# Decode values with the cached latents as the stationary operand, the last prompt values in three parts, rotary keys turned in pairs

## The chip, the cores and the metric

The kernel runs on the 8 cores of one Trainium2 chip as one program per core, without exchange between the cores. The metric is the device time of the slowest core in microseconds (us); the median of three runs of the kernel before is 872.64 us (871.75 to 872.95).

## What is computed

The reference is one inference step of a two-layer trunk. Layer 0 mixes tokens with multi-head latent attention, layer 1 with a short gated convolution, and both have a feed-forward part before and after the mixer. Each core takes 64 of the 512 prompt rows, two rows ahead of them, and one of the eight decode sequences. The part that the change touches is the attention of layer 0. For the decode row it is, cut to what matters:

```python
lat_all = concat([cache_latent[pages].reshape(2048, 256), ln])    # 2049 x 256
k  = mla_keys(lat_all, kr_all, w_uk, k_norm)                      # keys from latents and rotary keys
sc = einsum('qhd,khd->hqk', qs, k) * ATTN_SCALE
p  = softmax(sc, axis=-1)                                         # 8 heads x 2049
o_lat = einsum('hqk,kc->qhc', p, lat_all)                         # 8 heads x 256: the decode values
out = einsum('qhc,chd->qhd', o_lat, w_uv)
```

and for the prompt rows the same softmax over the 512 prompt keys, with the values kept in the 256-wide latent space and taken through `w_uv` behind that.

## The kernel before

The program is written by hand: each engine has its own list of instructions in the order of the code, and semaphores join them. There is no planner; the order on an engine is the order of the calls in `stage_B_pe`, `stage_B_act`, `stage_B_dve` and their helpers. Stage A is the first feed-forward part for all prompt rows, stage B the attention, stage C the rest of the trunk, which streams some 1 MB units of weights through 15 buffers (`load_units`, on the queue of SP).

**Keys.** The keys come in 21 tiles of 128 rows: 4 prompt tiles, one tile with the core's own rows and the decode row (tile `QT` = 4), and 16 cache pages. Each tile's latents are turned on TensorE (`turn_pe`, two transposes of 128x128 against `ident`), then ScalarE rounds them out of PSUM (`turn_act`) and VectorE keeps the rest (`turn_dve`); `keys_pe` makes the keys. For the five prompt-side tiles `turn_pe` also turns the 128x64 rotary key `kr[:, t, :]` with a third transpose (L1018), and `turn_act` copies it to `krT` (L1032). Cache tiles already turn their rotary keys in pairs, as one 128x128 block at every even page (L1020, L1034).

**Prompt values.** `values_pe(c, e, tiles)` (L1117) multiplies the latents of a key tile (stationary, 128x128, half `c` of the latent columns) with the softmax weights `sc` of the head group `e` (264 columns). There are four such sums of four tiles each; the last, `values_pe(1, 1)`, is cut in two halves.

**Decode values.** The decode softmax goes over several engines: VectorE finds the maximum per partition, TensorE turns it (L1314), VectorE reduces it and spreads it on a diagonal, TensorE sends it to all partitions (L1316), VectorE subtracts (L1614), ScalarE takes the exponential (L1481, `pd_made`). Then

```python
nc.tensor.matmul(ps[0:H, V_BANK, 0:CL], scd[:, t, :], rows, ...)          # L1322, t in 17 tiles
```

has the softmax weights `scd` (128x8) as the stationary operand and the 256 latent columns as the moving one, so that the result lies with the 8 heads on partitions. The sum of the weights is one more product (L1324). VectorE divides (L1631, L1632: `od`), TensorE turns the 8x256 result back in two transposes (L1328), and VectorE copies it into `oL` beside the prompt values (L1634). `wuv` then takes `oL` through the value weights (L1336, 16 products of 67 columns), behind it come the products with `w_o` (L1352). Three loads of stage C are held back until the values are done: `load_units` waits at L417 for `pvd_made` and at L420 for `pv_made`.

Of the kernel before, what the change touches and what calls it, by code (L numbers as in the profile page):

```python
# [26 lines left out]
ALU = mybir.AluOpType  # L27
# [4 lines left out]
P = 128  # L32
# [7 lines left out]
NQ = OWN + HALO  # L40
# [5 lines left out]
H = 8  # L46
NOPE = 128
ROPE = 64
# [5 lines left out]
CL = 256  # L54
KC = CL // P
# [3 lines left out]
PAGES = PAST // PAGE  # L59
# [22 lines left out]
QT = SEQ // P  # L82
# [101 lines left out]
class Chain:  # L184
# [5 lines left out]
    def link(self, ins):  # L190
        self.n += 1
        ins.then_inc(self.sem, 1)
        self.eng.wait_ge(self.sem, self.n)


def build(nc, a, out):
    ctx = ExitStack()
    with ctx:
        def sb(name, shape, dt=F32, scope=ctx):
            return scope.enter_context(nc.sbuf_tensor(name, shape, dt))  # L200

        def sem(name):
            return ctx.enter_context(nc.semaphore(name))

        ps = ctx.enter_context(nc.psum_tensor("ps", [P, 8, 512], F32))
# [4 lines left out]
        ident = sb("ident", [P, P])  # L210
        ones = sb("ones", [P, P])
# [51 lines left out]
        with ExitStack() as m:  # L263
# [7 lines left out]
            krT = sb("krT", [P, NT, P], F32, m)  # L271
# [5 lines left out]
            c_lat = sb("c_lat", [P, PAGES, CL], F32, m)  # L277
            lat = sb("lat", [P, NT, CL], F32, m)
            kr = sb("kr", [P, NT, ROPE], F32, m)
# [4 lines left out]
            with ExitStack() as r:  # L284
                sc = sb("sc", [P, QT, HQ], F32, r)
                mx = sb("mx", [P, HQ], F32, r)
# [8 lines left out]
            with ExitStack() as r:  # L295
                oL = sb("oL", [P, KC, H, R + 1], F32, r)
# [15 lines left out]
            scd = sb("scd", [P, PAGES + 1, H], F32, m)  # L312
            qss = sb("qss", [P, 4, H], F32, m)
            mred = sb("mred", [MB, 6], F32, m)
            dd = sb("dd", [P, 4, H], F32, m)
        with ExitStack() as m:
# [52 lines left out]
        kv_prod = sem("kv_prod")  # L369
        mxd_made, mxd_turned, dgd_made, bcd_made, scd_ready, pd_made = (  # L370
            sem("mxd_made"), sem("mxd_turned"), sem("dgd_made"), sem("bcd_made"), sem("scd_ready"), sem("pd_made"))
        psumd_made, pvd_made, od_made, od_turned = sem("psumd_made"), sem("pvd_made"), sem("od_made"), sem("od_turned")
        pv_made, oL_made, o_made, oT_hi_made, oT_made = (
            sem("pv_made"), sem("oL_made"), sem("o_made"), sem("oT_hi_made"), sem("oT_made"))
        x_turned, hf_made, hc_hi_made, hc_made = sem("x_turned"), sem("hf_made"), sem("hc_hi_made"), sem("hc_made")
# [95 lines left out]
        p, f = 0, 0  # L471
        for c, n in enumerate(CHUNKS):
# [8 lines left out]
            p, f = p + KD, f + n  # L481
# [466 lines left out]
        O_BANK = (0, 4)  # L948
        OUT_BANK = (2, 3)
        D_BANK = 7  # L950
        D_MX, D_BC = 0, P
        V_BANK = 3


# [6 lines left out]
        TURNS = KEYS  # L961
# [15 lines left out]
        def turned_to(i):  # L977

            kind, t = TURNS[i]
            if kind == "p":  # L980
                return latT_hi[:, t], latT_lo[:, t], krT[:, t, :]
            return ct_hi[:, ring(i)], ct_lo[:, ring(i)], ckT[:, t // 2 % 2, :]
# [17 lines left out]
        def turn_pe(pe, i):  # L1000

            kind, t = TURNS[i]
            b = TURN_BANK
            if i:
                pe.wait_ge(turn_made, i)
            else:
                pe.wait_ge(kv_made, b)
            if kind == "p":
                pe.wait_ge(lat_made, t + 1)
                pe.wait_ge(kr_made, 1)  # L1010
                rows, rot = lat[:, t], kr[:, t, :]
            else:
                pe.wait_ge(cache_in, 32)
                rows, rot = c_lat[:, t], c_kr[:, t // 2 * 2:t // 2 * 2 + 2, :].rearrange("p t c -> p (t c)")
            for c in range(KC):
                ins = nc.tensor.transpose(ps[:, b, c * P:(c + 1) * P], rows[:, c * P:(c + 1) * P], ident[:])
            if kind == "p":
                ins = nc.tensor.transpose(ps[0:ROPE, b, CL:CL + P], rot, ident[:])  # L1018
            elif t % 2 == 0:
                ins = nc.tensor.transpose(ps[:, b, CL:CL + P], rot, ident[:])  # L1020
            ins.then_inc(turned, 1)

        def turn_act(act, i):
            act.wait_ge(turned, i + 1)
            hi, lo, rot = turned_to(i)
            if TURNS[i][0] != "p" and ring_free(i):
                act.wait_ge(*ring_free(i))
            b = TURN_BANK
            if i == 0:
                act.wait_ge(zeros_made, 1)  # L1030
            if TURNS[i][0] == "p":
                nc.scalar.copy(rot[0:ROPE], ps[0:ROPE, b, CL:CL + P])  # L1032
            elif TURNS[i][1] % 2 == 0:
                nc.scalar.copy(rot, ps[:, b, CL:CL + P])  # L1034
            nc.scalar.copy(hi.rearrange("p c k -> p (c k)"), ps[:, b, 0:CL]).then_inc(turn_hi_made, 1)

# [61 lines left out]
        def packed(i, rows=P):  # L1098

            return ps[0:rows, QT_BANK[i // PACK], i % PACK * R:(i % PACK + 1) * R]  # L1100
# [12 lines left out]
        def values_pe(pe, c, e, tiles=range(QT)):  # L1113

            pe.wait_ge(p_made, e + 1)
            for i in tiles:
                mm = nc.tensor.matmul(ps[:, PV_BANK[2 * c + e], 0:HQ2], lat[:, i, c * P:(c + 1) * P],  # L1117
                                      sc[:, i, e * HQ2:(e + 1) * HQ2], start=i == 0, stop=i == QT - 1)
            return mm
# [119 lines left out]
        def stage_B_pe(pe):  # L1239
# [4 lines left out]
            for j in range(4):  # L1244
                pe.wait_ge(lo_made, DQ + j + 1)
                for i in range(2):
                    k = 2 * j + i
                    pe.wait_ge(own_made, k + 1)
                    mm = three(ps[:, CQ_BANK, :], ho_hi[:, k, :], ho_lo[:, k, :], *piece(DQ + j, i, QR), k == 0, k == KD - 1)
                mm.then_inc(piece_used, 1)  # L1250
                if j == 1:
                    pe.wait_ge(acc_made, 2 * (KD - 1))
                    pe.wait_ge(acc_own_made, 1)
                    for i in range(NT):
                        mm = nc.tensor.matmul(ps[:, 0, i:i + 1], acc[:, i * P:(i + 1) * P] if i < QT else acc_own[:],
                                              ones[:, 0:1], start=True, stop=True)
# [3 lines left out]
            for k in range(KD):  # L1260
                mm = nc.tensor.transpose(ps[0:R, X_BANK[k // 4], k % 4 * P:(k % 4 + 1) * P], x_own[:, k, :], ident[:])
            mm.then_inc(xrow_turned, 1)
            pe.wait_ge(cq_ready, 1)
            for k in range(KQ):
                mm = nc.tensor.transpose(ps[:, CQT_BANK, k * R:(k + 1) * R], cq[0:R, k * P:(k + 1) * P], ident[0:R, 0:R])
# [15 lines left out]
            for h in range(H):  # L1281
                o = H * NOPE + h * ROPE
                mm = nc.tensor.transpose(packed(H + h, ROPE), q_sb[0:R, o:o + ROPE], ident[0:R, 0:R])
# [8 lines left out]
            for c in range(KC):  # L1292
                for h in range(H):
                    mm = nc.tensor.matmul(packed(c * H + h), wukT[:, h, c * P:(c + 1) * P], qT_n[:, h, :], start=True, stop=True)
            mm = nc.tensor.matmul(ps[:, QT_BANK[2], BOTH:BOTH + H], twice[:],
                                  qT_r[0:ROPE, :, NQ], start=True, stop=True)
# [15 lines left out]
            values_pe(pe, 1, 0).then_inc(pv_made, 1)  # L1312
            pe.wait_ge(mxd_made, 1)
            nc.tensor.transpose(ps[0:H, D_BANK, D_MX:D_MX + P], dd[:, 0, :], ident[:]).then_inc(mxd_turned, 1)  # L1314
            pe.wait_ge(dgd_made, 1)
            nc.tensor.matmul(ps[:, D_BANK, D_BC:D_BC + H], ones[0:H, :], dd[0:H, 1, :], start=True, stop=True).then_inc(bcd_made, 1)  # L1316
            values_pe(pe, 1, 1, range(QT // 2))

            pe.wait_ge(pd_made, 1)
            for t in range(PAGES + 1):  # L1320
                rows = lat[:, QT, :] if t == 0 else c_lat[:, t - 1, :]
                nc.tensor.matmul(ps[0:H, V_BANK, 0:CL], scd[:, t, :], rows, start=t == 0, stop=t == PAGES)  # L1322
            pe.wait_ge(psumd_made, 1)
            nc.tensor.matmul(ps[0:H, V_BANK, CL:CL + 1], dd[:, 2, :], ones[:, 0:1], start=True, stop=True).then_inc(pvd_made, 1)  # L1324
            values_pe(pe, 1, 1, range(QT // 2, QT)).then_inc(pv_made, 1)
            pe.wait_ge(od_made, 1)
            for c in range(KC):
                mm = nc.tensor.transpose(ps[:, V_BANK, c * H:(c + 1) * H], od[:, c * P:(c + 1) * P], ident[0:H, 0:H])  # L1328
            mm.then_inc(od_turned, 1)

            pe.wait_ge(wuv_in, 16)
            for h in range(H):
                if h % HH == 0:
                    pe.wait_ge(oL_made, 3 + h // HH)
                for c in range(KC):
                    mm = nc.tensor.matmul(ps[:, O_BANK[h // HH], h % HH * R:(h % HH + 1) * R], wuv[:, c, h * VD:(h + 1) * VD],  # L1336
                                          oL[:, c, h, 0:R], start=c == 0, stop=c == KC - 1)
# [151 lines left out]
        both = rope_t[:].rearrange("p a c -> p (a c)")  # L1489
        psums, rden = both[:, 0:HQ], both[:, HQ:2 * HQ]  # L1490
        rope_sq = q_sq[:, 0:PAGES * ROPE]
        od = mx[0:H, 0:CL]

        def stage_B_dve(dve, step):
            link = step.link
# [68 lines left out]
            for i, n in packs(0, KC * H):  # L1564
                ins = nc.vector.tensor_tensor(ql[:, i:i + n, 0:R], pack(i, n), qh[:, i:i + n, 0:R], ALU.subtract)
# [54 lines left out]
            def keep_values(c, e):  # L1620
                return nc.vector.tensor_tensor(oL[:, c, e * HH:(e + 1) * HH, 0:NQ],
                                               ps[:, PV_BANK[2 * c + e], 0:HQ2].rearrange("p (h q) -> p h q", h=HH),
                                               rden[:, e * HQ2:(e + 1) * HQ2].rearrange("p (h q) -> p h q", h=HH), ALU.mult)
# [3 lines left out]
            keep_values(0, 1).then_inc(oL_made, 1)  # L1627
            dve.wait_ge(pv_made, 2)
            keep_values(1, 0).then_inc(oL_made, 1)
            dve.wait_ge(pvd_made, 1)  # L1630
            link(nc.vector.reciprocal(dd[0:H, 3, 1:2], ps[0:H, V_BANK, CL:CL + 1]))  # L1631
            nc.vector.tensor_scalar(od, ps[0:H, V_BANK, 0:CL], dd[0:H, 3, 1:2], None, ALU.mult).then_inc(od_made, 1)  # L1632
            dve.wait_ge(od_turned, 1)
            nc.vector.tensor_copy(oL[:, :, :, NQ], ps[:, V_BANK, 0:KC * H].rearrange("p (c h) -> p c h", c=KC)).then_inc(oL_made, 1)  # L1634
            dve.wait_ge(pv_made, 3)
            keep_values(1, 1).then_inc(oL_made, 1)
            for e in range(2):
# [643 lines left out]
```

## Time and profile before

| What | before |
|---|---|
| median of 3 runs | 872.64 us |
| the profiled execution | 871.38 us |
| its span on the slowest core (core 7) | 869.8 us |
| spans of the 8 cores | 866.8 to 869.8 us |
| TensorE busy on core 7 | 843.0 us (97%) |
| VectorE busy | 705.7 us (81%) |
| ScalarE busy | 528.2 us (61%) |

The profile is one execution. A span runs from the first to the last instruction of a core; the execution's own time is 1.6 us more. PE are TensorE's products, PEld its weight loads, DVE is VectorE, ACT ScalarE, SPq the queue of SP that issues the loads of weights. An fp32 product shows as two instructions on PE, here called passes. Products are pipelined, so the duration of one is longer than the distance to the next.

### The profile page before, as it was taken

How to read it: one execution, taken by the hardware profiler on the slowest of the kernel's cores; microseconds unless marked ns; L12 is line 12 of the kernel's file. 1: busy time of each engine (PE TensorE's matmuls, PEld its weight loads, DVE VectorE, ACT ScalarE, POOL GpSimd, SP SyncE). 2: the span in 40 equal slices, each digit the busy share in tenths (PEclk: the TensorE clock that was granted, in tenths of full speed). 3: DMA queues.
4: the chain of work that ended last, by engine and by line, in shares of the span. 5: the costliest groups of instructions: out<-in, count | busy, mean ns of one | idle time of the engine just before them, and what ended most of it. 6: DMA issues, size and time to landing. Idle time of an engine off the chain costs nothing.

```text
span 869.8 us, 16715 instructions; the slowest of 8 cores (866.8 to 869.8 us)
## 1 busy us (share of the span) xinstructions
PE 843.0 (97%) x5444; PEld 694.3 (80%) x5444; DVE 705.7 (81%) x816; ACT 528.2 (61%) x745; POOL 195.5 (22%) x188
## 2 busy tenths in 40 slices
PE   4999999999999999999999999999999999999998
PEld 4999999999999999997889966556755575555656
DVE  4888969969976776888466846998899988989896
ACT  5843553553553355566453426978797778878874
POOL 3554604605632450594000000000000000000000
PEclk9999999999999999999999999999999999999999
DMA  8422232232324224249523269999999999999991
GB/s 246 132 93 102 79 116 99 95 101 98 127 65 130 93 85 145 98 172 312 202 90 108 68 204 280 293 340 348 346 327 341 345 341 325 343 346 343 323 346 47
DMA packets 27887, 176.07 MB, mean 202 GB/s; under 512 B 4080, under 2 KB 4746, under 8 KB 8732
## 3 DMA queue, kind: packets, MB, share of 16 engines
q1 hardware_dynamic: 27084, 170.18, 58.9%
q0 software_dynamic: 720, 4.82, 1.8%
q8 instruction: 47, 0.77, 0.4%
q14 instruction: 36, 0.29, 0.1%
HBM read 174.63 MB, written 0.37 MB: 201 GB/s over the span
## 4 chain that ended last, share of the span: by engine, by line
PE 85%; DVE 4%; issue 4%; ACT 3%; DMA 1%; POOL 1%; SPq 0%; DVEq 0%; ACTq 0%; POOLq 0%
PE ps L494 17%; PE ps L1780 14%; PE ps L1352 10%; PE ps L503 7%; PE ps L1784 7%; PE ps L505 7%; PE ps L504 7%; PE ps L1064 5%; PE ps L1366 3%; DVE w_lo L459 2%; DMA raw<-in_stream 1%; PE ps L990 1%; PE ps L992 1%; PE ps L991 1%; PE ps L1117 1%
## 5 line engine op out<-in xcount | busy, mean ns | idle before, releaser
L459 DVE TENSOR_TENSOR w_lo<-raw,w_hi 128x1024 fp32r<-128x1024 f32 (+2 forms) x206 | 247.2, 1215 | 41.6 <-ACT w_hi L452 39.5
L452 ACT CAST w_hi<-raw 128x1024 fp32r<-128x1024 f32 (+2 forms) x206 | 188.8, 927 | 100.4 <-PE ps L494 42.4
L459 DVE TENSOR_TENSOR w_lo<-raw_c,w_hi 128x1024 fp32r<-128x1024 f32 x136 | 159.5, 1217 | 6.5 <-ACT w_hi L452 4.4
L452 ACT CAST w_hi<-raw_c 128x1024 fp32r<-128x1024 f32 x136 | 139.2, 1051 | 26.2 <-PE ps L1784 11.6
L1780 PE MATMUL ps<-w_hi,hc_hi 128*67 128x512 f32 (+1 forms) x336 | 125.9, 380 | 1.0 <-DVE w_lo L459 1.0
L1780 PE MATMUL ps<-w_lo,hc_hi 128*67 128x512 f32 (+1 forms) x336 | 124.8, 376 | 0.0
L1784 PE MATMUL ps<-w_hi,hc_lo 128*67 128x512 f32 (+1 forms) x336 | 97.0, 378 | 0.0
L505 PE MATMUL ps<-h_hi,w_lo 128*128 128x258 f32 x304 | 86.0, 283 | 0.0
L503 PE MATMUL ps<-h_hi,w_hi 128*128 128x258 f32 x304 | 85.9, 282 | 0.0
L504 PE MATMUL ps<-h_lo,w_hi 128*128 128x258 f32 x304 | 85.5, 281 | 0.0
L1780 PEld LDWEIGHTS ps<-w_hi,hc_hi 128*67 128x67 f32 x336 | 46.2, 138 | 29.3 <-issue 4.3
L494 PE MATMUL ps<-g_lo,w_hi 128*128 128x258 f32 x332 | 67.4, 284 | 0.0
L494 PE MATMUL ps<-g_hi,w_hi 128*128 128x258 f32 x332 | 67.1, 284 | 0.0
L494 PE MATMUL ps<-g_hi,w_lo 128*128 128x258 f32 x332 | 66.9, 283 | 0.0
L1784 PEld LDWEIGHTS ps<-w_hi,hc_lo 128*67 128x67 f32 x336 | 45.4, 137 | 26.8
L503 PE MATMUL ps<-mix_hi,w_hi 128*128 128x258 f32 x228 | 65.1, 286 | 1.7 <-DVE w_lo L459 1.0
L1780 PEld LDWEIGHTS ps<-w_lo,hc_hi 128*67 128x67 f32 x336 | 46.1, 137 | 24.7
L505 PE MATMUL ps<-mix_hi,w_lo 128*128 128x258 f32 x228 | 64.5, 283 | 0.0
L504 PE MATMUL ps<-mix_lo,w_hi 128*128 128x258 f32 x228 | 64.4, 282 | 0.0
L645 POOL TENSOR_TENSOR raw<-raw 128x512 f32<-128x512 f32 x19 | 30.1, 1583 | 144.4 <-DMA raw<-in_stream 72.3
L504 PEld LDWEIGHTS ps<-h_lo,w_hi 128*128 128x128 f32 x304 | 57.5, 189 | 0.0
L503 PEld LDWEIGHTS ps<-h_hi,w_hi 128*128 128x128 f32 x304 | 57.4, 189 | 0.0
(378 smaller groups left out, 1809.9 us busy)
## 6 DMA issues: line engine op xcount, KB each, us to landing
raw_c<-in_stream SPq DMA_DIRECT2D x68, 1024.0 KB, 19.1
raw<-in_stream SPq DMA_DIRECT2D x62, 1024.0 KB, 9.2
raw_k<-in_stream SPq DMA_DIRECT2D x8, 1024.0 KB, 19.3
raw_s<-in_stream SPq DMA_DIRECT2D x8, 1024.0 KB, 19.4
raw<-in_stream SPq DMA_DIRECT2D x14, 512.0 KB, 3.6
raw<-in_stream SPq DMA_DIRECT2D x10, 640.0 KB, 3.9
xT<-in_xT SPq DMA_DIRECT2D x4, 516.0 KB, 9.2
wukT<-in_w_ukT POOLq DMA_DIRECT2D x1, 1024.0 KB, 8.9
```

The source lines that it names most:

```text
L452: nc.scalar.copy(kept(q)[0], raw_piece(q)).then_inc(hi_made, 1)
L459: nc.vector.tensor_tensor(lo, raw_piece(q), hi, ALU.subtract).then_inc(lo_made, 1)
L494: mm = nc.tensor.matmul(ps[:, b0 + b, 0:HALF], x, y[:, b * HALF:(b + 1) * HALF], start=s, stop=e)
L503: nc.tensor.matmul(o, wh, mh(k), start=fresh and k == 0, stop=False, skip_group_check=not fresh)
L504: nc.tensor.matmul(o, wh, ml(k), start=False, stop=False, skip_group_check=not fresh)
L505: mm = nc.tensor.matmul(o, wl, mh(k), start=False, stop=k == KH - 1, skip_group_check=not fresh)
L645: nc.gpsimd.tensor_tensor(half_of(0, 1), g1, u1, ALU.add)
L1064: mm = nc.tensor.matmul(ps[:, b + i, 0:w], x[:, c, :], m[:, c, i * w:(i + 1) * w], start=s, stop=last)
L1352: mm = nc.tensor.matmul(ps[0:R, b, :], x, w[:, q % NW, i * 512:(i + 1) * 512], start=first, stop=False)
L1366: mm = nc.tensor.matmul(ps[0:R, b, :], x, w[:, q % NW, i * 512:(i + 1) * 512], start=False, stop=end)
L1780: nc.tensor.matmul(ps[0:R, bank, 0:w], hc_hi[:, k, :], m, start=start, stop=False)
L1784: mm = nc.tensor.matmul(ps[0:R, bank, 0:w], hc_lo[:, k, :], piece(q, k - ks[0], w)[0], start=False, stop=k == KD - 1)
```

## The change

It has three parts.

1. The decode values are computed turned. The latents (128x128 blocks, each half `c` of the columns of each of 17 tiles) become the stationary operand and the weights `scd` (8 columns) the moving one; the result is `ps[:, V_BANK, c*8:(c+1)*8]` with the latent columns on partitions, where `oL` wants it. The sum of the weights is taken with `ones` (128x128) as the stationary operand, so that it stands on every partition; VectorE takes its reciprocal and multiplies the values with it straight into `oL`. The division on 8 partitions, the two transposes back and the copy are gone, and with them the semaphores `od_made` and `od_turned`.
2. `values_pe(1, 1)` is cut in three: tiles 0 and 1 between the two small products of the decode softmax, tile 2 before the wait for the exponentials, tile 3 behind the decode values.
3. The rotary keys of prompt tiles 0 and 1, and of 2 and 3, are turned as one 128x128 block with the even tile, and ScalarE makes both copies then; tile 4 is turned together with tile 3 and copied from the upper 64 partitions.

```diff
@@ turn_pe
-                rows, rot = lat[:, t], kr[:, t, :]
+                rows, two_of = lat[:, t], min(t, QT - 1)
+                rot = kr[:, two_of:two_of + 2, :].rearrange("p t c -> p (t c)")
...
-            if kind == "p":
-                ins = nc.tensor.transpose(ps[0:ROPE, b, CL:CL + P], rot, ident[:])
-            elif t % 2 == 0:
+            if t % 2 == 0:
                 ins = nc.tensor.transpose(ps[:, b, CL:CL + P], rot, ident[:])
@@ turn_act
-            if TURNS[i][0] == "p":
-                nc.scalar.copy(rot[0:ROPE], ps[0:ROPE, b, CL:CL + P])
-            elif TURNS[i][1] % 2 == 0:
+            if TURNS[i][0] == "p" and i == QT:
+                nc.scalar.copy(rot[0:ROPE], ps[ROPE:, b, CL:CL + P])
+            elif TURNS[i][0] == "p" and i % 2 == 0:
+                for e in range(2):
+                    nc.scalar.copy(krT[0:ROPE, i + e, :], ps[e * ROPE:(e + 1) * ROPE, b, CL:CL + P])
+            elif TURNS[i][0] == "c" and TURNS[i][1] % 2 == 0:
                 nc.scalar.copy(rot, ps[:, b, CL:CL + P])
@@ stage_B_pe
+            values_pe(pe, 1, 1, range(0, 2))
             pe.wait_ge(dgd_made, 1)
             nc.tensor.matmul(ps[:, D_BANK, D_BC:D_BC + H], ones[0:H, :], dd[0:H, 1, :], start=True, stop=True).then_inc(bcd_made, 1)
-            values_pe(pe, 1, 1, range(QT // 2))
+            values_pe(pe, 1, 1, range(2, 3))
             pe.wait_ge(pd_made, 1)
-            for t in range(PAGES + 1):
-                rows = lat[:, QT, :] if t == 0 else c_lat[:, t - 1, :]
-                nc.tensor.matmul(ps[0:H, V_BANK, 0:CL], scd[:, t, :], rows, start=t == 0, stop=t == PAGES)
-            pe.wait_ge(psumd_made, 1)
-            nc.tensor.matmul(ps[0:H, V_BANK, CL:CL + 1], dd[:, 2, :], ones[:, 0:1], start=True, stop=True).then_inc(pvd_made, 1)
-            values_pe(pe, 1, 1, range(QT // 2, QT)).then_inc(pv_made, 1)
-            pe.wait_ge(od_made, 1)
             for c in range(KC):
-                mm = nc.tensor.transpose(ps[:, V_BANK, c * H:(c + 1) * H], od[:, c * P:(c + 1) * P], ident[0:H, 0:H])
-            mm.then_inc(od_turned, 1)
+                for t in range(PAGES + 1):
+                    rows = lat[:, QT, :] if t == 0 else c_lat[:, t - 1, :]
+                    mm = nc.tensor.matmul(ps[:, V_BANK, c * H:(c + 1) * H], rows[:, c * P:(c + 1) * P], scd[:, t, :],
+                                          start=t == 0, stop=t == PAGES)
+                if c == 0:
+                    pe.wait_ge(psumd_made, 1)
+                    nc.tensor.matmul(ps[:, D_BANK, D_DEN:D_DEN + H], ones[:], dd[:, 2, :], start=True, stop=True
+                                     ).then_inc(dend_made, 1)
+            mm.then_inc(pvd_made, 1)
+            values_pe(pe, 1, 1, range(3, QT)).then_inc(pv_made, 1)
@@ stage_B_dve
+            dve.wait_ge(dend_made, 1)
+            link(nc.vector.reciprocal(dd[:, 3, :], ps[:, D_BANK, D_DEN:D_DEN + H]))
             dve.wait_ge(pvd_made, 1)
-            link(nc.vector.reciprocal(dd[0:H, 3, 1:2], ps[0:H, V_BANK, CL:CL + 1]))
-            nc.vector.tensor_scalar(od, ps[0:H, V_BANK, 0:CL], dd[0:H, 3, 1:2], None, ALU.mult).then_inc(od_made, 1)
-            dve.wait_ge(od_turned, 1)
-            nc.vector.tensor_copy(oL[:, :, :, NQ], ps[:, V_BANK, 0:KC * H].rearrange("p (c h) -> p c h", c=KC)).then_inc(oL_made, 1)
+            nc.vector.tensor_tensor(oL[:, :, :, NQ], ps[:, V_BANK, 0:KC * H].rearrange("p (c h) -> p c h", c=KC),
+                                    dd[:, 3, :].unsqueeze(1).to_broadcast([P, KC, H]), ALU.mult).then_inc(oL_made, 1)
```

On TensorE, from the last prompt values to the value weights (L1117 prompt values, L1314 and L1316 the two small products of the decode softmax, L1322 the decode values, L1324 their sum, L1328 the transposes back, L1336 the value weights; the size is that of the result), the order before is:

```order
L1117 MATMUL ps<-sc,lat 128x264 x12
L1314 MATMUL ps<-ident,dd 8x128
L1316 MATMUL ps<-dd,ones 128x8
L1117 MATMUL ps<-sc,lat 128x264 x2
L1322 MATMUL ps<-lat,scd 8x256
L1322 MATMUL ps<-c_lat,scd 8x256 x16
L1324 MATMUL ps<-ones,dd 8x1
L1117 MATMUL ps<-sc,lat 128x264 x2
L1328 MATMUL ps<-ident,mx 128x8 x2
L1336 MATMUL ps<-oL,wuv 128x67 x16
```

Now, with lines moved by a few (L1119 prompt values, L1316 and L1319 the small products, L1326 the decode values, L1330 their sum, L1340 the value weights):

```order
L1119 MATMUL ps<-sc,lat 128x264 x12
L1316 MATMUL ps<-ident,dd 8x128
L1119 MATMUL ps<-sc,lat 128x264 x2
L1319 MATMUL ps<-dd,ones 128x8
L1119 MATMUL ps<-sc,lat 128x264
L1326 MATMUL ps<-scd,lat 128x8
L1326 MATMUL ps<-scd,c_lat 128x8 x16
L1330 MATMUL ps<-dd,ones 128x8
L1326 MATMUL ps<-scd,lat 128x8
L1326 MATMUL ps<-scd,c_lat 128x8 x16
L1119 MATMUL ps<-sc,lat 128x264
L1340 MATMUL ps<-oL,wuv 128x67 x16
```

Two tiles of prompt values moved ahead of the second small product, one stays behind it and one behind the decode values; the decode values are 34 products of 8 columns in place of 17 of 256, and the transposes back are gone.

On ScalarE, from the turn of prompt tile 2 to that of tile 4 (L1032 the copies of the rotary keys, L1035 the rounded latents, L1438 and L1441 the turned queries, L1077 squares of keys), the order before is:

```order
L1077 ACTIVATE ksq<-ps 128x1024
L1032 COPY krT<-ps 64x128
L1035 CAST latT_hi<-ps 128x256
L1438 ACTIVATE qT_n<-ps,qk 128x469
L1438 ACTIVATE qT_n<-ps,qk 128x67
L1441 ACTIVATE qT_r<-ps,qk 64x402
L1441 ACTIVATE qT_r<-ps,qk 64x134
L1077 ACTIVATE ksq<-ps 128x1024
L1032 COPY krT<-ps 64x128
L1035 CAST latT_hi<-ps 128x256
```

and now:

```order
L1079 ACTIVATE ksq<-ps 128x1024
L1034 COPY krT<-ps 64x128 x2
L1037 CAST latT_hi<-ps 128x256
L1442 ACTIVATE qT_n<-ps,qk 128x469
L1442 ACTIVATE qT_n<-ps,qk 128x67
L1445 ACTIVATE qT_r<-ps,qk 64x402
L1445 ACTIVATE qT_r<-ps,qk 64x134
L1079 ACTIVATE ksq<-ps 128x1024
L1037 CAST latT_hi<-ps 128x256
```

The copy for tile 3 moved from behind the turned queries to the copy of tile 2, ahead of them; tiles 0 and 1 changed in the same way.

## Rows read from the trace of the kernel before

**Rows 1.** The page: busy time by engine, and shares of the chain that ended last.

```profile
PE 843.0 (97%) x5444; PEld 694.3 (80%) x5444; DVE 705.7 (81%) x816; ACT 528.2 (61%) x745; POOL 195.5 (22%) x188
...
PE 85%; DVE 4%; issue 4%; ACT 3%; DMA 1%; POOL 1%; SPq 0%; DVEq 0%; ACTq 0%; POOLq 0%
```

**Rows 2.** The chain of waits, 503.7 to 525.1 us: start us, us, what.

```profile
503.89 5.44 PE ps L1117 x24
...
510.94 1.09 PE ps L1117 x4
512.03 7.43 PE ps L1322 x34
...
519.49 1.09 PE ps L1117 x4
520.58 0.23 PE ps L1328 x2
...
520.90 0.20 DVE oL L1634
...
521.24 3.76 PE ps L1336 x32
```

**Rows 3.** The timeline, 509.4 to 512.0 us: start us, us, instruction, [idle before it].

```profile
510.59 0.35 PE L1316 MATMUL ps<-dd,ones 8*128 8x8 f32 x2 [0.86 <-DVE dd L1612]
...
511.44 0.32 ACT L1481 ACTIVATE scd<-scd 128x136 f32<-128x136 f32 x1 [2.27 <-DVE scd L1614]
...
511.96 0.10 PEld L1322 LDWEIGHTS ps<-lat,scd 128*8 128x8 f32 x2 [0.34 <-issue]
```

**Rows 4.** Weight loads: timelines of PEld, one line's min/median/max ns, one chain row.

```profile
503.45 0.34 PEld L1068 LDWEIGHTS ps<-qrd,ckT 128*128 128x128 f32 x2
503.71 0.19 PEld L1117 LDWEIGHTS ps<-sc,lat 128*128 128x128 f32 x1
...
L1068 PEld LDWEIGHTS ps<-qrd,ckT x32: 187/188/189, 435.8 to 503.6; 128*128 128x128 f32 x32
...
521.20 3.65 PEld L1336 LDWEIGHTS ps<-oL,wuv 128*128 128x128 f32 x32 [0.50 <-issue]
...
417.14 0.50 PE ps L1280 x8
```

**Rows 5.** Stretches of core 7 (length, busy us by engine, PEclk) and one wait in them.

```profile
437.60:440.65 3.05, 3.05 (x23) 2.98 (x21) 2.24 (x6) 0.65 (x4) 0.00 (x0) 1.00 0.00 0
440.65:443.64 2.99, 1.36 (x10) 1.10 (x9) 2.99 (x6) 2.76 (x5) 0.00 (x0) 1.00 0.00 0
443.64:447.05 3.41, 3.41 (x15) 3.30 (x14) 1.40 (x3) 0.46 (x1) 0.00 (x0) 0.50 0.74 243
...
442.22 0.41 PE L1016 MATMUL ps<-ident,c_lat 128*128 128x128 f32 x2 [1.34 <-DVE ct_lo L1040]
```

**Rows 6.** First and last starts of two lines, on core 7 and then on core 0.

```profile
L1294 PE MATMUL ps<-qT_n,wukT x32: 275/275/278, 422.4 to 425.8; 128*128 128x67 f32 x32
L1117 PE MATMUL ps<-sc,lat x32: 386/386/490, 503.7 to 520.2; 128*128 128x264 f32 x32
...
L1294 PE MATMUL ps<-qT_n,wukT x32: 275/275/297, 422.7 to 426.2; 128*128 128x67 f32 x32
L1117 PE MATMUL ps<-sc,lat x32: 386/386/490, 502.5 to 519.0; 128*128 128x264 f32 x32
```

**Rows 7.** The chain of waits, 417.5 to 426.2 us.

```profile
418.33 0.12 PE ps L1018
...
420.70 0.15 ACT krT L1032
```

**Rows 8.** SP's own waits; a stretch as in rows 5; the longest wait of ScalarE from 530 us on.

```profile
SPq L417 <- PE ps L1324: 14.2, 1, 14.2
...
850.00:860.00 10.00, 10.00 (x73) 8.41 (x72) 9.04 (x10) 7.74 (x10) 0.00 (x0) 1.00 0.04 14
...
ACT w_hi L452 <- PE ps L1784: 20.7, 62, 0.6
```

More of the change, by code:

```diff
@@ L371, in build @@
             sem("mxd_made"), sem("mxd_turned"), sem("dgd_made"), sem("bcd_made"), sem("scd_ready"), sem("pd_made"))
-        psumd_made, pvd_made, od_made, od_turned = sem("psumd_made"), sem("pvd_made"), sem("od_made"), sem("od_turned")
+        psumd_made, pvd_made, dend_made = sem("psumd_made"), sem("pvd_made"), sem("dend_made")
         pv_made, oL_made, o_made, oT_hi_made, oT_made = (
@@ L950, in build @@
         D_BANK = 7
-        D_MX, D_BC = 0, P
+        D_MX, D_BC, D_DEN = 0, P, 2 * P
         V_BANK = 3
@@ L1491, in build @@
         rope_sq = q_sq[:, 0:PAGES * ROPE]
-        od = mx[0:H, 0:CL]
         def stage_B_dve(dve, step):
```

## The prediction

> **What bounds the kernel now.** I read the page first: TensorE is busy for 97% of the span and carries 85% of the chain that ended last [rows 1]. So a change counts if it moves TensorE. Next the chain around the decode values: from 510.94 us to the value weights at 521.24 us it never leaves TensorE but for the copy of the turned values [rows 2]. Then the timeline just ahead of them, to see what TensorE waits for there: 0.86 us for the diagonal, and 0.34 us (on the side of the weight loads) for the exponentials, which end at 511.76 us [rows 3]. Behind the attention nothing waits for a load: ScalarE's longest wait from 530 us on is for TensorE, and the stream of weights is over in the stretch of 850 to 860 us, where DMA is busy for 4% [rows 8]. A shift of TensorE at 521 us should therefore reach the end in full.
>
> **The decode values.** Before, 17 products of 256 columns are 34 passes in 7.43 us, and with their sum TensorE is taken from 512.03 to 519.49 us, 7.46 us [rows 2]. Now there are 34 products and one for the sum, so 70 passes, each with a 128x128 load and 8 columns to stream. What does such a pass cost? The nearest row is L1068, the same shape: its two loads span 0.34 us, each takes 0.188, so the second starts at 503.45 + 0.34 - 0.19 = 503.60, and the load behind it at 503.71: 0.11 us for a load with an 8-column pass between. L1336, 32 loads in 3.65 us, gives (3.65 - 0.19) / 31 = 0.112 us [rows 4]. I take 0.112: 70 x 0.112 = 7.84 us, **+0.38** against 7.46. The low bound is a pass of a transpose of 67 columns, 0.50 / 8 = 0.061 us [rows 4]: 4.3 us, -3.2. Above, the bound is the same load at half the clock, which is the first case below.
>
> **What ends around them.** They begin where they do now, at 511.96 us: the exponentials release them, and that path (diagonal, second small product, VectorE, ScalarE) is not shortened. Tiles 0 and 1 of the prompt values are four passes of 5.44 / 24 = 0.227 us [rows 2], 0.91 us put into a wait of 0.86 [rows 3]; if they don't fit, the diagonal's product is late by up to 0.1 us. Tile 2 stands in the wait for the exponentials, where four passes stood. Behind the decode values the chain now has 1.09 us of prompt values, 0.23 of transposes and 0.43 from 520.81 to 521.24 for the copy: 1.75 us from 519.49 [rows 2]. Now there is tile 3, two passes, 0.45 us, and beside it VectorE's product into `oL`, which takes the 0.43 us of the copy and its hand-overs and begins when the last thin pass has drained; so 0.54 us. That is **-1.21**; with the +0.38, **-0.83 us**. VectorE's reciprocal lies under the second half of the decode values.
>
> **The rotary keys.** Tiles 1 and 3 lose a transpose, 0.12 us each on TensorE; tile 3 loses a copy on ScalarE, 0.15 us, right on the chain behind the turned queries [rows 7]. Before the queries' copy TensorE is dense, so 0.11 + 0.15 = **-0.26 us** in the path. The copies that tiles 0 and 2 gain lie in ScalarE's slack; if tile 0's did not, 0.15 would come back. Tile 4 trades one transpose for one as long. The chain in the keys behind goes on through ScalarE and VectorE, so the 0.26 stays.
>
> **SP's queue.** L417 holds three loads back for the end of the decode values, and waits 14.2 us for it [rows 8]. That end moves from 519.49 to about 511.96 + 7.84 + 0.2 = 520.0 us, so three loads go out some 0.5 us later. What hides it: no one waits for a load later on.
>
> So far the sum is -0.83 - 0.26 = **-1.1 us**, 0.13%. A measurement of this kernel can tell about 0.2%, 1.75 us, from no change.
>
> **First case, the clock falls (0.54).** The sum holds only at the full clock. On core 7 the granted clock fell once. In the stretch before, TensorE was busy for 1.36 of 2.99 us, with one idle piece of 1.34 us; then the clock stood at half, the 1.2 GHz level, for 3.41 us of back-to-back products, and 15 products ran where 23 ran in 3.05 us earlier [rows 5]. Core 0 had no fall there: it went from L1294 to L1117 in 502.5 - 422.7 = 79.8 us, core 7 in 503.7 - 422.4 = 81.3 [rows 6], so that one fall cost 1.5 us. Now compare the decode stretch: 8 columns at 0.227 / 264 us each are 0.007 us of streaming in a pass of 0.112, for 7.8 us on end. If the gate goes by what the products stream, this is thinner than the stretch after which the clock fell; if a weight load counts as work, it is a full one. No row shows a long run of full loads with thin products. L1336 and L1294 come nearest, with 67 columns (0.056 us) in 0.112, and over them the clock stayed up. I hold streaming for the likelier measure, since it is the array's work, not by much.
>
> The price, from rows: say the fall comes 3.0 us after the thin passes begin, as it came after the idle piece. Then 27 passes are done and 43 take twice as long: +4.8 us. Tile 3 adds 0.45, the 32 passes of the value weights 32 x 0.112 = 3.6. The clock came back after 3.41 us of products of 264 and 344 columns [rows 5]; the next dense ones are those with `w_o`, so another 3.41 / 2 = 1.7. Together 10.5, and with the -1.1, **+9.4 us**. If the time to the return runs already from tile 3 on, it is 4.8 + 1.7 = 6.5, net +5.4. If the clock falls within the first half microsecond (it has gaps behind it from 509.4 us on), 66 passes double: 13.1, net +12. A single stretch like that on core 7, 1.5 us, would leave +0.4. I take +9.4, because the row of the return is one of dense products: 871.38 + 9.4 = 880.8 us for the execution that was profiled, span 869.8 + 9.4 = 879.2. That execution stands 1.26 us under the median of the runs, so the forecast is 872.64 + 9.4 = **882.0 us**; its own range is 878.0 to 884.5.
>
> **Rival: the clock holds (0.31).** All as above without a fall: 872.64 - 1.1 = 871.5 us, no change. For it: TensorE never stands idle in the stretch, and a fall is on record only behind idle time. The Trainium skill ("TensorE: Matmul & The Clock Gate", section "Why this matters for your kernels") asks for no long idle gaps between bursts to keep the clock; by that rule this rival would be the forecast, 871.5. The trace agrees only in part: there the clock fell behind one gap of 1.34 us [rows 5], with products on both sides.
>
> **Rival: passes are short (0.10), the faster side.** If a load of 128 columns hides at the pace of the transposes, 0.061 us [rows 4], the decode values take 70 x 0.051 = 3.5 us less than the sum has, and with the clock held the time is 872.64 - 1.1 - 3.5 = 868.0 us. It decides below 0.103 us per pass, where 70 passes give 0.65 us beyond the 1.1. Against it stand the L1068 and L1336 loads at 0.11. The Trainium skill (the same page, section "Back-to-back issue gap") puts products of up to 64 columns at some 25 ns from start to start; by it the 70 passes would take an estimated 1.8 us and the kernel 865.5 us. The loads of L1068, with 8 columns, stand against that.
>
> **Rival: the gain is starved (0.05).** The loads behind L417 come 0.5 us later and TensorE 1.1 us earlier; if some core has less than 1.6 us of lead at the end of the weight stream, it waits there, and gives back up to the 1.1: 872.6, no change. The row of waits shows no such wait on core 7 today.
>
> **How the numbers follow.** Slower by over 0.2% is the first case: 0.54. No change is the clock that holds, 0.27 of its 0.31, and the starved gain: 0.32. Faster is the short pass and a tail of 0.04 of the clock that holds (a rotary part or an end around the decode values worth 0.7 us more than I see): 0.14. The range must take in both heaps: from 870.8, the case of 871.5 with its own scatter, to 884.5, the early fall. It leaves out the short pass and the tails, less than 2 in 10.
>
> **What would show it.** Right: PEclk at 0.50 in a stretch that begins between 512 and 517 us on all or most cores, loads of the decode values 0.22 us apart in it, and the value weights begin at 524 to 527 us, not at 521.2. With the clock held: 70 passes in about 7.8 us, value weights at 520.1 us, krT's part 0.26 us earlier. Wrong in its base: passes closer than 0.1 us, or a fall of the clock that TensorE's later waits absorb, so that the end does not move with it.

## The result, and the profile after

The changed kernel takes 880.74 us (median of six runs, 880.12 to 882.86), beside 872.42 us for the kernel before: a ratio of 1.010 (95% interval 1.0089 to 1.0111), so 1.0% slower. Medians are of all runs; the ratios leave out runs in which the cores of one die, or of both, ran markedly longer at a lower granted clock. The execution that was profiled took 880.85 us with a span of 879.3; core 5 is the slowest. Busy time and clock on its page:

```profile
span 879.3 us, 16774 instructions; the slowest of 8 cores (874.4 to 879.3 us)
PE 851.8 (97%) x5474; PEld 705.9 (80%) x5474; DVE 705.9 (80%) x815; ACT 528.4 (60%) x745; POOL 194.2 (22%) x188
PE   3999999999999999999999999999999999999998
PEclk9999999999999999999999977999999999999999
```

TensorE is busy 851.8 us where it was 843.0 [rows 1], for 30 instructions more; VectorE and ScalarE are busy as long as before. The two sevens in PEclk are the place. The chain of waits of core 5 there (start us, us, what):

```profile
510.54 0.98 PE ps L1119 x4
511.52 0.33 PE ps L1319 x2
...
512.33 0.33 ACT scd L1485
512.66 0.14 issue
512.79 4.21 PE ps L1326 x34
517.00 0.43 PE ps L1330 x2
517.43 7.25 PE ps L1326 x34
524.68 1.08 PE ps L1119 x2
525.76 6.73 PE ps L1340 x32
532.49 7.57 PE ps L1356 x24
```

L1326 is the decode values, L1330 their sum, L1119 the prompt values, L1340 the value weights, L1356 the products with `w_o`. The value weights took 3.76 us before, now 6.73 [rows 2], though no line of them changed; the last prompt tile takes 1.08 us for two passes where four took 1.09. The stretches of core 5 tell why (length, busy us by engine with counts, PEclk behind POOL's count):

```profile
core 5: us, PE busy (x) PEld busy (x) DVE busy (x) ACT busy (x) POOL busy (x), PEclk, DMA share, GB/s
512.80:516.30 3.50, 3.50 (x32) 3.50 (x32) 1.37 (x4) 0.00 (x0) 0.00 (x0) 1.00 0.96 325
516.30:525.70 9.40, 9.40 (x44) 9.19 (x43) 0.39 (x2) 0.00 (x0) 0.00 (x0) 0.50 0.33 139
525.70:532.50 6.80, 6.80 (x34) 6.80 (x33) 0.87 (x2) 0.38 (x1) 0.00 (x0) 0.50 0.76 272
532.50:536.80 4.30, 4.30 (x11) 2.32 (x11) 0.95 (x2) 1.43 (x2) 0.00 (x0) 0.50 0.72 303
536.80:540.00 3.20, 3.20 (x14) 1.67 (x13) 2.02 (x3) 2.10 (x2) 0.00 (x0) 1.00 0.00 0
```

TensorE is busy without a break, and the clock stands at half, 1.2 GHz, from 516.3 to 536.8 us: 32 passes in 3.50 us ahead of it, 34 in 7.25 in it. All eight cores show this fall, 17 to 20 us long. It begins 2.4 to 4.2 us after a core's first thin pass, and ends 2.1 to 5.0 us after its first product with `w_o`. From the first thin pass to the first value weight it is 12.1 to 13.8 us, where the old form took 9.27 to 9.28 on every core.

The rotary keys, on the chain of core 5:

```profile
409.96 0.26 ACT krT L1034
...
411.68 0.41 PE ps L1017 x2
...
418.65 0.48 PE ps L1285 x8
...
420.81 0.91 ACT ksq L1079
421.72 0.26 ACT latT_hi L1037
...
422.86 0.41 PE ps L1017 x2
```

The copy to `krT` between `ksq` and the latents' copy [rows 7] is gone. From the first transpose of tile 0 to the first queries' product the eight cores take 14.26 us in the mean, 14.38 before.

### The profile page after: what moved, and what is told of

The parts are those of the page before. It is cut to its first block, busy times and chain, and to the rows that moved or that the text cites. A ratio compares the mean times of both kernels' runs of the same rounds, so it can differ in the third digit from the quotient of the medians.

```text
span 879.3 us, 16774 instructions; the slowest of 8 cores (874.4 to 879.3 us)
## 1 busy us (share of the span) xinstructions
PE 851.8 (97%) x5474; PEld 705.9 (80%) x5474; DVE 705.9 (80%) x815; ACT 528.4 (60%) x745; POOL 194.2 (22%) x188
## 4 chain that ended last, share of the span: by engine, by line
PE 82%; DVE 6%; issue 5%; ACT 3%; DMA 2%; POOL 1%; SPq 0%; DVEq 0%; ACTq 0%; POOLq 0%
PE ps L494 14%; PE ps L1783 14%; PE ps L1356 10%; PE ps L1787 7%; PE ps L503 7%; PE ps L505 7%; PE ps L504 7%; PE ps L1066 5%; PE ps L1370 3%; DVE w_lo L459 2%; DMA raw<-in_stream 2%; PE ps L1326 1%; PE ps L990 1%; PE ps L992 1%; PE ps L991 1%
## 6 DMA issues: line engine op xcount, KB each, us to landing
raw<-in_stream SPq DMA_DIRECT2D x14, 512.0 KB, 3.6
```

## The experiments

The theory: passes that stream 8 columns bring the clock down, however busy TensorE is with loads. The rivals: the short idle pieces ahead of them do it, or loads don't count at any width. One correction to the expectations on record: a product of float32 operands is executed as two passes, and there are two latent blocks, not four. So the 34 passes of a half are one block, and 68 added products are 136 passes.

**Wider passes, same loads** (`e1_wide`, `e5_wide128`). Only the moving operand and its place in PSUM change, and VectorE skips the copies when it reads; the columns beyond the first 8 are copies that nothing reads. (In the cuts of this section `nc.tensor.` is left out.)

```diff
-  matmul(ps[:, V_BANK, c * H:(c + 1) * H], rows[:, c * P:(c + 1) * P], scd[:, t, :], ...)
+  matmul(ps[:, V_BANK, c * D_W:(c + 1) * D_W], rows[:, c * P:(c + 1) * P],
+         scd[:, t, :].unsqueeze(1).to_broadcast([P, D_W // H, H]), ...)      # D_W = 64, then 128
```

> The changed kernel with every decode values pass streaming 64 columns (the 8 columns of scd read eight times over) past the same 128x128 load of cached latents; loads, their number and their order stay, and so do the short idle pieces of TensorE between 509 and 513 us. Theory A (the clock falls because the passes stream next to nothing): no fall at the decode values on any core, 70 passes in 7.8 us, value weights at about 520.1 to 521 us, total 871.3 to 871.6 us, which is the sum without the clock (-1.1). Theory B (the idle pieces ahead of the passes bring the fall) and theory C (loads count for nothing however wide the product): the fall stays, passes 0.21 us apart, total 880 to 881.

At 64 columns the profiled execution (871.19 us) has no fall at the decode values on any core, and from the first pass to the first value weight it is 8.44 us on every core: 0.83 less than the old form. But the median is 875.48 us, ratio 1.0025 (1.0009 to 1.0040): of the eleven runs that the ratio rests on four lie from 871.2 to 872.4, seven from 874.8 to 876.9. In those seven one or two cores are some 5 to 7 us longer than the median of the others, with a mean clock of 0.990 to 0.996. By that mean, as an estimate (twice the missing share of the span), such a core stood at half clock for 7 to 18 us. But the profiled execution holds no such core, so where it lost the time is not shown.

> The changed kernel with 128 columns streamed in every decode values pass (the 8 of scd read sixteen times over), loads as they are. At 64 columns some executions had one or two cores 4 to 6 us longer than the rest, with a granted clock of 0.990 to 0.994 where 1.0 is usual, and the median was 875.5 us. Theory A (what the passes stream decides, and 64 columns are near the point where it turns): at 128 no core falls in any execution; passes at 0.112 to 0.115 us, since 128 columns at 0.227/264 us each are 0.110 us; value weights 8.2 to 8.7 us behind the first pass; total 871.3 to 871.8, all runs close together. Rival (the long cores at 64 columns have another cause, such as the idle pieces between 509 and 513 us): long cores again, median 874 to 876.

At 128 columns the median is 872.26 us, ratio 1.0001 (0.9991 to 1.0012). Seven of the nine runs that the ratio rests on lie from 870.9 to 872.3, two at 873.7 and 874.7 with one longer core each. So the long cores are rarer, not gone. The chain of core 5:

```profile
512.57 0.33 ACT scd L1486
512.90 0.14 issue
513.03 4.03 PE ps L1327 x34
517.07 0.12 PE ps L1331 x2
517.19 3.90 PE ps L1327 x34
521.09 0.45 PE ps L1120 x2
521.53 3.75 PE ps L1341 x32
```

And one stretch around it on core 5, columns as above, in the changed kernel and then with 128 columns:

```profile
508.00:537.00 29.00, 28.56 (x135) 24.80 (x134) 5.71 (x17) 3.82 (x7) 0.96 (x2) 0.65 0.68 246
508.00:537.00 29.00, 28.55 (x178) 21.71 (x177) 12.27 (x25) 9.05 (x13) 1.07 (x2) 1.00 0.86 283
```

TensorE is busy for the same 28.6 us in both, but its clock is 1.00 on average where it was 0.65, and all eight cores have 1.00 there. Sixteen times the columns, and the passes are faster: 0.115 to 0.119 us, where the thin ones went to 0.213. It is not the loads, whose number and order are those of the change, and not the idle pieces ahead, which stand as they were (0.31 us of TensorE just before the first pass, on core 5 of both). From the first pass to the first value weight it is 8.49 us on seven cores and 8.66 on one, 0.6 to 0.8 less than before. Yet the total is only 0.1 us under the kernel before, not 1.1; the last experiment takes that up.

**Half thin, half wide** (`e2_half`): block 0 at 8 columns, block 1 at 64.

```diff
+  reps = 1 if c < KC // 2 else D_W // H
+  matmul(ps[:, V_BANK, c * D_W:c * D_W + reps * H], ..., scd[:, t, :].unsqueeze(1).to_broadcast([P, reps, H]), ...)
```

> The changed kernel with the first two of the four latent blocks thin (34 passes of 8 columns, about 4 us with the sum) and the last two at 64 columns. Theory A: the fall came 2.4 to 4.2 us after the thin passes began on the eight cores, so it should still come on most of them, near the end of the thin half, but the wide passes behind it should let the clock back earlier than 17 to 20 us: 3.5 to 10 us at half clock, total 872.5 to 877. If what counts is the whole run of thin passes, no fall: 871.3 to 871.6. Theory B: nothing changes, 880 to 881.

880.74 us, ratio 1.0098 (1.0082 to 1.0113): the whole loss for half the thin passes. The fall comes on all cores 2.3 to 3.9 us after the first of them, and the wide half does not end it. Two stretches of core 1, the wide half and then mostly value weights:

```profile
520.00:525.00 5.00, 5.00 (x24) 4.88 (x23) 0.19 (x1) 0.00 (x0) 0.00 (x0) 0.50 0.00 0
525.00:532.00 7.00, 7.00 (x34) 6.86 (x32) 0.87 (x2) 0.38 (x1) 0.00 (x0) 0.50 0.61 197
```

Passes of 64 columns held a clock of 2.4 GHz on all cores of the profiled `e1_wide`; here, at 1.2 GHz, they take 0.21 us each and don't bring it back. The hoped-for early return was a miss.

**What brings it back** (`e4_wuv`): thin decode values, but value weights of 128 columns, each product reading its own head and part of the neighbour's (VectorE clears a padding column for it, and the two copies behind skip what isn't needed).

```diff
-  matmul(ps[:, O_BANK[h // HH], h % HH * R:(h % HH + 1) * R], wuv[...], oL[:, c, h, 0:R], ...)
+  odd = h % 2 * (P - R - 1)
+  at, to = (c * H + h) * (R + 1) - odd, h % HH * P - odd
+  matmul(ps[:, O_BANK[h // HH], to:to + P], wuv[...], oL[:].rearrange("p c h r -> p (c h r)")[:, at:at + P], ...)
```

> The changed kernel, thin decode values and all, with the 32 passes of the value weights streaming 128 columns each, not 67, past the same loads (61 of them go to columns that nothing reads). The prediction's step: the clock comes back only behind the dense products with w_o, as the value weights stream too little. If streaming brings the clock back, it now comes back in the value weights, some 3 to 7 us earlier: value weights and products with w_o together 2 to 4 us shorter, total 877 to 879. If only the dense products with w_o count, or the time since the fall, nothing changes: 880 to 881, fall of 17 to 20 us.

878.45 us, ratio 1.0064 (1.0049 to 1.0078). The falls are 10 to 14 us long, and end 1.8 to 4.8 us after the first value weight, as they ended 2.1 to 5.0 us after the first product with `w_o` in the changed kernel. Core 5, two stretches within the value weights and behind:

```profile
525.80:528.90 3.10, 3.10 (x16) 3.04 (x15) 0.43 (x1) 0.00 (x0) 0.00 (x0) 0.50 0.41 119
528.90:534.00 5.10, 5.10 (x33) 3.87 (x33) 1.20 (x3) 1.91 (x4) 0.00 (x0) 1.00 1.01 377
```

The same loads, wider products, and an earlier return: neither `w_o` itself nor the time since the fall decides.

**Thin passes with nothing idle ahead** (`e6_thin`): the kernel before, with thin passes between two heads of the dense products with `w_o`.

```diff
   rows_product(OUT_BANK, oT_hi[:, h, :], oT_lo[:, h, :], WO + h, h == 0).then_inc(piece_used, 1)
+  if h == 2:
+      for t in range(68):
+          matmul(ps[:, D_BANK, 3 * P:3 * P + H], ident[:], ones[:, 0:H], start=True, stop=True)
```

> The kernel before with 68 added thin passes (8 columns of ones past a load of the identity, into columns that nothing reads) between the third and the fourth head's products with w_o, in a dense stretch with no idle time of TensorE ahead of them. At the full clock they cost 68 x 0.112 = 7.6 us. Theory A (thin passes bring the fall by themselves): the clock falls on all cores 2.4 to 4.2 us after they begin, the rest of them runs 0.21 us apart (+3.5 us) and the dense products behind at half for 2 to 5 us (+1 to 2.5): total 872.6 + 7.6 + 4.5 to 6 = 884.5 to 886. Theory B (idle pieces ahead are needed): no fall, 880.0 to 880.4.

900.05 us, 27.7 above the kernel before, and a fall on all eight cores, 2.5 to 5.6 us after their first thin pass. Core 1, whose thin passes start from 529.6 to 555.0 us:

```profile
525.60:529.80 4.20, 4.20 (x22) 2.55 (x20) 1.80 (x3) 2.48 (x3) 0.00 (x0) 1.00 0.96 357
529.80:533.20 3.40, 3.40 (x34) 3.40 (x32) 2.31 (x2) 1.04 (x1) 0.00 (x0) 1.00 0.83 282
533.20:555.40 22.20, 22.20 (x106) 22.20 (x106) 0.00 (x0) 0.00 (x0) 0.00 (x0) 0.50 0.09 38
555.40:560.60 5.20, 5.20 (x13) 2.84 (x13) 1.23 (x1) 1.04 (x1) 0.00 (x0) 0.50 0.00 0
```

Dense work, no idle time at all, then 3.4 us of thin passes, and the clock halves. The total missed what was expected, since the passes are 136: 15.2 us at 0.112, and 27.7 - 15.2 = 12.5 for the clock (here 106 x 0.097 = 10.3, and half of 5.2). So no idle piece ahead is needed. The Trainium skill ("TensorE: Matmul & The Clock Gate", section "Why this matters for your kernels") asks for no long idle gaps between bursts; this trace does not agree that this suffices, with 22.20 of 22.20 us busy at half clock.

**The rotary keys alone** (`e3_rotary`): the edits to `turn_pe` and `turn_act` on the kernel before.

> The kernel before with the rotary keys of two prompt tiles turned as one block, and nothing else. The prediction's term: -0.26 us (0.11 of a transpose and 0.15 of a copy of tile 3), total 872.1 to 872.3, the queries' product 0.26 us nearer to the first block of queries' transposes. Rival: the copy that tile 0 gains is on the path, -0.1 us or nothing. Either is under what the total can tell, so the trace of the stretch from the queries' transposes to the queries' product decides.

872.04 us, ratio 0.9995 (0.9986 to 1.0004): nothing that the total can tell. From the first transpose of tile 0 to the first queries' product it is 14.19 to 14.28 us, 14.34 to 14.43 before, so 0.15 us: tile 3's copy, and not the transpose.

**A version that is faster than both** (`e7_wide_fill`, `e9_wide_fill2`), and its control (`e8_before_fill`, `e10_before_fill2`). The fall of [rows 5] is on two to five cores of every execution profiled so far. Six products of the key kind fill the wait ahead of it, in the version with 128 columns and in the kernel before.

```diff
+  if n == SOFT_FROM + 1:
+      pe.wait_ge(ksq_made, n - 1)
+      for _ in range(6):
+          matmul(ps[:, key_bank(n), 0:SPAN], latT_hi[:, 0, 0, :], wuk_hi[:, 0, 0:SPAN], start=True, stop=True)
```

> The changed kernel with decode values passes of 128 columns, and with six added products of 344 columns (latents of tile 0 past the key weights, into a bank that the next key tile overwrites) in the wait of 1.3 us that TensorE has for a turned cache tile at 442 us, just ahead of the 3.41 us fall that some cores have there. The fall costs a core 1.5 us from the queries' product to the values (81.3 where 79.8 is usual), and the slowest core mostly has it. Theory A (the fall there too comes from TensorE streaming little): no core falls at 441 to 448, 79.8 on all eight, slowest core 1.0 to 1.5 us shorter, total 870.0 to 870.9. Rival (that fall has nothing to do with the wait): some cores keep it, total 871.5 to 872.3; or the products run over the wait's end and cost up to 0.3 us.

> The kernel before with the same six products in the same wait, and nothing else, as the control of the other. Theory A: no core falls at 441 to 448, total 871.0 to 871.6. Against it the other kernel then shows what the turned decode values and the rotary blocks are worth with the clock held: 0.83 us around the decode values and 0.13 us in the rotary keys, so 0.9 to 1.0 us less here than there. If the clock goes by something else, 872.3 to 872.9.

On the chip of these two every kernel was near 890 us, the one before at 891.07, with a granted clock of 0.81 in many stretches behind 530 us, and on some cores in short ones before 320 us; their ratios, 0.9982 (0.9967 to 0.9997) and 1.0002 (0.9986 to 1.0018), say little. From the queries' product to the values the records are clean: no fall at 441 to 448 us on any core of either, and 79.7 to 79.9 us from the first queries' product to the first prompt value on all sixteen. Both ran again:

> The kernel with wide passes and the six added products once more, on a chip where the kernel before runs at its usual 872 us: on the last one all kernels, that of before too, were near 890 us, with a granted clock of 0.81 in stretches behind 530 us. Up to there the records agree with theory A: 79.8 us from the queries' product to the values on all eight cores. So 870.0 to 870.9 us here, 0.2% less than the kernel before. Rival: the slowest core is set by something else than this fall, and the total is 871.5 to 872.3.

> The kernel before with the six products in the wait, once more on a chip at its usual pace: 871.0 to 871.6 by theory A, and 0.9 to 1.0 us above the kernel with wide passes and the same products. Rival: 872.3 to 872.9.

Wide passes and filler: 871.90 us beside 873.49 for the kernel before, ratio 0.9970 (0.9942 to 0.9998). Filler alone: 872.78 us, ratio 0.9989 (0.9979 to 0.9998). Again no core of either has the fall at 441 us. Over the runs that the ratios rest on the medians are 871.45, 872.28 and 873.41: about 1.1 us for the filler and 0.8 for the wide turned values with the rotary blocks, near the 0.9 that the pieces make in the traces. By the intervals the filler alone, and both together, are just clear of no change. The 0.8 between the two, with 9 runs of each and a scatter of some 3 us, isn't by the medians; the mean of all cores falls as much, from 868.81 to 868.02, but the late weights told of next may have a share in it. The totals missed what was expected: 871.90 and 872.78 lie in the ranges put down for the rival, that something besides this fall sets the slowest core. The kernel before is a microsecond above its usual time on this chip too, but that is not all. In the profiled filler run the slowest core (872.3 us) has no fall at 441 us. It has one at 22.7 us, and at the end it waits for weights: two cores take 347.5 and 347.0 us behind the first product with `w_o`, the other six 344.8 to 345.0. Core 0 of the first, where [rows 5] had 1.36 us busy of 2.99 and then half clock:

```profile
440.00:443.50 3.50, 3.34 (x22) 3.00 (x20) 2.69 (x8) 2.07 (x5) 0.00 (x0) 1.00 0.07 23
443.50:447.00 3.50, 3.02 (x20) 2.81 (x20) 2.96 (x5) 1.80 (x3) 0.00 (x0) 1.00 0.17 28
```

## Why the prediction was right, and the step that missed

**The fall.** Forecast 882.0 us, measured 880.74, the first case. The fall came 2.4 to 4.2 us after the thin passes began, taken as 3.0; that this fits is partly luck, as the 3.0 was taken over from a fall behind idle time, and `e6_thin` has up to 5.6. The reason given, that streaming and not loading keeps the clock, is shown by the wide passes and by the thin ones behind dense work.

**Its price, a little too high.** Between the same marks core 5 lost 12.76 - 8.44 = 4.3 us on the thin passes and tile 3 (5.25 foreseen), 6.69 - 3.56 = 3.1 on the value weights (3.6 foreseen) and 347.08 - 345.14 = 1.9 behind the first product with `w_o` (1.7 foreseen): 9.4 where 10.5 was summed. With -0.83 and -0.13 that is 8.4, and the medians differ by 8.3. That the profiled execution came out at 880.85 where 880.8 was said is luck: its slowest core reached tile 0's transposes 1.0 us later than that of the execution before (409.02, 408.01), which has nothing to do with the change. A load at half clock starts 0.213 us after the last, not 0.224, and more of the passes ran before the fall.

**The return.** It was put behind the products with `w_o`, taken as 1.7 us of loss; the start was right, and the time to the return, 2.1 to 5.0 us, holds the 3.4. That the time to the return runs from tile 3 on is out: the value weights, 6.69 us of them on every core, did not bring the clock back, nor did the wide half of `e2_half`.

**The ends around the decode values.** -0.83 us forecast; with 64 columns and the clock held, 8.44 against 9.27 is -0.83, and tile 3 follows 7.84 us after the first pass, as summed. The decode values begin 8.24 us after the first prompt value, 8.22 before, so the third part's late product cost 0.02 of its 0.1.

**The rotary keys: the step that missed.** -0.26 was 0.11 for a transpose and 0.15 for tile 3's copy; 0.13 to 0.15 was measured. The premise that TensorE is dense ahead of the queries' copy, so that a transpose less is time less, did not hold. The products behind tile 1's transposes begin 0.34 us after the first of these with three transposes and with two, so nothing moves up (6.47 us from its transposes to the queries' transposes, 6.48 before); what holds them is not shown. Tile 3's transposes stand beside ScalarE's chain, which alone sets the next one. The copy that tile 0 gained (0.26 us, at 409.96) is hidden: 2.66 us to tile 1's transposes, 2.65 before.

**The rivals.** The clock did not hold. Short passes are out: 0.111 us from start to start at full clock. (Their bound was divided a little low, 0.50 / 8 is 0.0625 and not 0.061, which leaves its 868.0 as it is.) The starved gain is out where it was put: behind the first product with `w_o` the eight cores take 344.7 to 345.1 us with 128 columns, and 344.7 to 345.1 before. But the lead of the weights is thin: on the chip of the last two runs ScalarE waits for weights on seven cores of `e9_wide_fill2`, at a loss of 0.5 us on one, and two cores of `e10_before_fill2` lose some 2 to 3 us.

**The small gain in the total.** That the 0.9 us of gain in the traces is not seen in 872.26 was not foreseen. Over the runs behind that ratio the mean of all cores falls by 0.7 us (868.79 to 868.09), but the metric takes the slowest, and in the profiled execution that one is among the five cores with the fall at 441 us; two more runs have an odd long core. With the filler in both kernels the medians differ by 0.8. What makes the long cores of the wide versions stays open.

## What to carry to other kernels

Before turning a product so that its short side moves, set the time that its columns stream beside the time of the loads: a long run of loads with almost nothing streamed (here 8 columns, about 0.007 us in a pass of 0.11) keeps TensorE busy and can halve its clock, and the neighbours behind it then pay as much as the passes themselves (here 5.0 us beside 4.3). If the turned form is wanted, copies in the moving operand are nearly free as long as they hide under the load (8.49 us with 128 columns, 8.44 with 64). Read PEclk in the stretch and not the busy share, and look at every core, as the slowest one may be set by a fall somewhere else.

## What the hardware showed beyond that

At the same place and with the same loads, 64 columns held a clock that was up on all eight profiled cores, and did not raise one that was down; in seven of eleven runs a core or two lost time that no trace locates. Six needless products, 1.0 us of work in a wait of 1.3, took a fall away that cost 1.5 us on the cores that had it: none of the 32 cores of the four profiled executions with them has it, two to five of eight did without them.
